# Eleven pairs and five down groups, with the operands made behind the output projection

## What was changed

The first chunk becomes a pair like the others (N_GU is 11, so 22 pairs), the down projection has five Winograd groups, and only one chunk is left for the ordinary form at the end. The operands are no longer normalised before the products: they are made of h times the gain, tile by tile, while the output projection runs, and the inverse root of each row multiplies the gate (before the sigmoid) and the gated product instead. h goes through a buffer of two tiles to DRAM. The sums of squares and the spreading of the root to rows are put among the products of the first pair. VectorE makes the first two of four weight sums of each pair but the first.

```diff
-N_GU = FCH - 1
+N_GU = FCH
-GROUPS = (N_GU - 2) // 2
+GROUPS = (N_GU - 1) // 2
 # TensorE: removed, the ordinary first chunk
-            tile(T_FFN, bank_a, 0, ALL, hg_hi, hg_lo, ready=hg_lo_ready, between=sum_squares)
-            tile(T_FFN + 1, bank_b, 1, ALL, hg_hi, hg_lo, between=spread_rows)
-            tile(T_FFN + 2, bank_a, 0, ALL, hg_hi, hg_lo)
-            tile_by_blocks()
-            for n in range(2, KD):
-                for r in range(2):
-                    down_first(n, r)
 # TensorE: in pair(p)
+                    if p == 0 and i == 1:
+                        sum_squares()      # 18 matmuls of one column, 9 before
+                    if p == 0 and i == 4:
+                        spread_rows()
 # TensorE: at the end
-                for f in range(2):
-                    mm = last_down(i, f)
+                last_down(i)
 # VectorE: operands during the output projection
+            for k in range(KH):
+                add_x(k)
+                first_sum(k)
+                op_low(B11, k)
+            for k in range(KH - 1):
+                add_x(KH + k)
+                other_sums(k)
+                op_low(T1, k)
+                op_low(B21, k)
+                op_low(T2, k)
+            for j in (T3, B22, T4):
+                for k in range(KH - 1):
+                    op_low(j, k)
+            add_x(KD - 1)
+            other_sums(KH - 1)
+            for j in (T1, T2, B21, T3):
+                op_low(j, KH - 1)
+            mean_square(psum[:, 4, 0:TT])
+            op_low(B22, KH - 1)
+            op_low(T4, KH - 1)
+            inverse_root(2, diag2)
 # VectorE: the root on the gate, three quarters (the fourth with its copy out of PSUM)
+            def scale_gate(q, c):
+                dve.wait_ge(c_taken, 8 * c + q)
+                tt_(at_quarter(gs, q), at_quarter(gs, q), row_quarter(q), MUL).then_inc(gate_scaled, 1)
 # VectorE: two weight sums of the next pair, called once in gate_take and once in up_take
+            def next_sums(p):
+                a11, _, a21, a22 = [raw_piece(1 - p % 2, m, h) for m in range(2) for h in range(2)]
+                dve.wait_ge(pair_in[1 - p % 2], 32 * (p // 2 + 1))
+                dve.wait_ge(piece_lo, 7 * (p - 1) + 3)
+                dve.wait_ge(sums_ready, 4 * p)
+                tt_(sum1[:, :], a21, a22, ADD).then_inc(sums_ready, 1)
+                dve.wait_ge(sums_ready, 4 * p + 1)
+                tt_(sum2, sum1[:, :], a11, SUB).then_inc(sums_ready, 1)
 # VectorE: the root on the gated product, in up_take
-                dve.wait_ge(sig_used, 4 * c + 4)
+                for q in (C11, C22, C12, C21):
+                    dve.wait_ge(sig_used, 4 * c + q)
+                    tt_(at_quarter(gs, q), at_quarter(gs, q), row_quarter(q), MUL).then_inc(f_scaled, 1)
+                if p + 1 < N_PAIR:
+                    next_sums(p + 1)
 # GpSimd: in pair_low(p), gone for all pairs but the first
-                pool.tensor_tensor(sum1[:, :], a21, a22, ALU.add).then_inc(sums_ready, 1)
-                pool.tensor_tensor(sum2, sum1[:, :], a11, ALU.subtract).then_inc(sums_ready, 1)
 # ScalarE: after output tile n
+                act.activation(raw_halves(n), htmp[:, n % 2, :].rearrange("p (h t) -> p h t", h=2), ACT.Copy,
+                               scale=gains[:, 1, n:n + 1]).then_inc(raw_ready, 1)
 # SyncE: h tiles through a buffer of two
+            def load_h(n):
+                if n >= 2:
+                    sp.wait_ge(h_out, 16 * (n - 1))
+                    sp.wait_ge(raw_ready, n - 1)
+                    sp.wait_ge(sq_ready, n - 1)
+                sp.dma_start(htmp[:, n % 2, :], xT[n * P:(n + 1) * P, :]).then_inc(xt_in[n], 16)
...
```

More of the change, by code:

```diff
@@ L241, in sq_adds, with low_tile, high_tile, raw_halves @@
         def sq_adds(b):
[L243 to L256, removed]
-        def raw_tile(j, k):
-            ap, k0 = [h for h in halves(raw_a, raw_b, j) if h[1] <= k][-1]
-            return ap[:, k - k0, :]
+            return KD - 2 + 5 * b
+        LOW_SLOT = {B11: 0, T1: 1, T2: 2, B21: 3, T3: 4, B22: 5, T4: 6}
+        def raw_tile(j, k):
+            return raw_at[:, 4 * LOW_SLOT[j] + k, :]
+        def low_tile(j, k):
+            return low_of[:, 4 * LOW_SLOT[j] + k, :]
+        def high_tile(j, k):
+            return hi_a[:, 4 * j + k, :] if j < T3 else hi_b[:, 4 * (j - T3) + k, :]
+        def raw_halves(n):
+            i = n if n < KH else 12 + n - KH
+            step = 24 if n < KH else 8
+            return raw_at[:, i:i + step + 1:step, :]
         def couple(q):
@@ L713, in _, with tile @@
         def _(pe):
-            def tile(t, banks, slot, terms, hi, lo, ready=None, between=None):
+            def tile(t, banks, slot, terms, hi, lo, ready=None, freed=None):
                 if not (isinstance(t, int) and t < 2):
@@ L726, in tile @@
                                            start=(i == 0 and step == 0), stop=(i == len(terms) - 1 and step == 2))
-                    if between is not None:
-                        between(i)
+                    if freed is not None and i in (1, 3, 5):
+                        mm.then_inc(freed, 1)
                 mm.then_inc(tile_done, 1)
@@ L1074, in _ @@
                 if i in (0, 4):
[L1075 to L1078 removed]
+                    pe.wait_ge(wt_lo_ready, 1 + i // 4)
+                last_down(i)
                 if i >= KD and i % KD == 0:
@@ L1274, in _, with squares, raw_h @@
                 glu(n, n % 2, landed(S_OUT + n - 6))
-            def squares(n, i0, src):
+            def squares(n):
+                src = htmp[:, n % 2, :]
                 if n >= 3:
-                    act.wait_ge(sq_used, i0 + n - 2)
+                    act.wait_ge(sq_used, n - 2)
                 act.activation(sq[:, n % 2, :] if n else sq_sum[:, :], src, ACT.Square).then_inc(sq_ready, 1)
-            for n in range(KD):
-                split(S_OUT + n + 2, n % 2, landed(S_OUT + n + 2), T_OUT + n + 1)
+            def raw_h(n):
@@ L1315, in op_high @@
                 else:
[L1316 to L1319 removed]
+                    act.wait_ge({T1: t1_ready, T2: t2_ready, T3: t3_ready, T4: t4_ready}[j], k + 1)
+                if j in (T3, B22, T4):
+                    act.wait_ge(x_freed, {T3: 1, B22: 2, T4: 3}[j])
@@ L1414, in down_high, with out_tile @@
                 act.activation(down_hi(g, j), down_raw(g, j), ACT.Copy).then_inc(down_hi_ready, 1)
-            act.wait_ge(tile_done, T_FFN + 4)
-            for j in (B11, T1, T3, T2):
-                op_high(j)
-            pair_high(0, 0)
-            pair_high(0, 1)
-            op_high(B21)
-            op_high(B22)
-            pair_high(0, 2)
-            pair_high(0, 3)
-            op_high(T4)
-            for c in range(N_GU - 1):
+            def out_tile(n):
+                if n < KD - 2:
+                    split(S_OUT + n + 2, n % 2, landed(S_OUT + n + 2), T_OUT + n + 1)
+                else:
+                    pair_high(0, 2 * (n - KD + 2))
+                    pair_high(0, 2 * (n - KD + 2) + 1)
+                raw_h(n)
+                squares(n)
+            for n in range(KH):
+                out_tile(n)
+                op_high(B11, n)
+                op_high(T1, n)
+            for n in range(KH, KD - 1):
+                out_tile(n)
+                op_high(B21, n - KH)
+                op_high(T2, n - KH)
+            for j in (T3, B22, T4):
+                for k in range(KH - 1):
+                    op_high(j, k)
+            out_tile(KD - 1)
+            op_high(T2, KH - 1)
+            k = KH - 1
+            gate_phase(0, (((op_high, B21, k), (op_high, T3, k)), ((op_high, B22, k), (op_high, T4, k), (root, 2)), ()))
+            up_phase(0)
+            for c in range(1, N_GU - 1):
                 gate_phase(c)
@@ L1470, in _ @@
                 if o == OUTS - 4:
-                    for k in range(4):
+                    for k in range(2):
                         last_f_high(k)
                 if o == OUTS - 2:
-                    for f in (1, 0):
-                        for half in range(2):
-                            last_high(f, half)
+                    for half in range(2):
+                        last_high(half)
             def chunk_root(b):
@@ L1543, in low, with first_sums @@
                                    ALU.subtract).then_inc(piece_lo, 1)
+            def first_sums():
+                a11, _, a21, a22 = [raw_piece(1, m, h) for m in range(2) for h in range(2)]
+                pool.wait_ge(pair_in[1], 32)
+                pool.tensor_tensor(sum1[:, :], a21, a22, ALU.add).then_inc(sums_ready, 1)
+                pool.wait_ge(sums_ready, 1)
+                pool.tensor_tensor(sum2, sum1[:, :], a11, ALU.subtract).then_inc(sums_ready, 1)
             def pair_low(p):
@@ L1584, in duo_low @@
                     pool.tensor_tensor(duo_low_at(d, i), raw, duo_hi(7 * d + i), ALU.subtract).then_inc(piece_lo, 1)
-            for p in range(N_PAIR):
+            first_sums()
```

(19 more changed lines are left out.)

512 lines of the change are left out of this document (186 added, 326 removed).

## What the kernel has to compute

```python
merged = sigmoid(gate_ssm) * a_out + sigmoid(gate_pool) * p_out
h = h + merged @ w_out
n2 = rmsnorm(h, g_ffn)            # h * rsqrt(mean(h*h) + eps) * g_ffn
h = h + (silu(n2 @ w_ffn_gate) * (n2 @ w_ffn_up)) @ w_ffn_down
y = rmsnorm(h, g_final)
```

## The kernel as it stood

| What | Value |
|---|---|
| Median of three runs | 1264.2 us |
| Profiled execution, own time | 1260.13 us |
| Span of the profile | 1258.3 us |
| PE busy | 1225.0 us (97%) |
| DVE busy | 748.6 us (59%) |
| ACT busy | 430.8 us (34%) |
| POOL busy | 655.3 us (52%) |
| DMA | 135.03 MB, mean 107 GB/s |

### One profiled run, no edit

The page is one execution under the profiler, slowest core; times in us unless marked ns, Lnnn a source line. Parts: engine busy times, 40 slices in busy tenths (PEclk is TensorE's granted clock), DMA queues, the critical chain, the costliest instruction groups (busy, mean ns, idle before and its releaser), DMA issues.

```text
span 1258.3 us, 20883 instructions
## 1 busy us (share of the span) xinstructions
PE 1225.0 (97%) x8798; PEld 1215.2 (97%) x8798; DVE 748.6 (59%) x909; ACT 430.8 (34%) x599; POOL 655.3 (52%) x391
## 2 busy tenths in 40 slices
PE   7999999999999999998999999999999999999997
PEld 7999999999999999998999999999999999999997
DVE  6795798828645533349943232436443479997635
ACT  5613311425212222314433333444334443334221
POOL 2312112111222225513887787878887799898631
PEclk9999999999999999998999999999999999999998
DMA  9269522154153451113322152313222263214003
GB/s 328 90 148 173 112 87 73 52 124 161 55 182 123 149 174 50 43 43 98 141 70 77 60 171 69 95 44 101 85 86 70 92 250 137 103 53 152 34 27 112
DMA packets 141030, 135.03 MB, mean 107 GB/s; under 512 B 10480, under 2 KB 121200, under 8 KB 140944
## 3 DMA queue, kind: packets, MB, share of 16 engines
q1 hardware_dynamic: 139792, 133.74, 34.9%
q10 hardware_dynamic: 1152, 0.06, 0.1%
HBM read 97.94 MB, written 32.57 MB: 104 GB/s over the span
## 4 chain that ended last, share of the span: by engine, by line
PE 78%; DVE 13%; issue 4%; DMA 1%; ACT 1%; POOL 1%; SPq 0%; DVEq 0%; ACTq 0%; POOLq 0%
PE psum L724 32%; PE psum L954 30%; PE psum L1006 8%; PE psum L1034 4%; DVE acc L1613 2%; DVE S L1613 2%; DVE low_b L1613 1%; DVE low_a L1613 1%; PE psum L744 1%; DVE sc_a L1613 1%; DVE raw_a L1613 1%; DVE sc_b L1613 1%; DMA f_raw<-f_scratch 1%; DMA xs<-in_x_turned 1%; PE psum L836 1%
## 5 line engine op out<-in xcount | busy, mean ns | idle before, releaser
L1503 POOL TENSOR_TENSOR w_lo<-stage,w_hi 128x1024 fp32r<-128x1024 f32 (+1 forms) x50 | 121.3, 2427 | 427.8 <-ACT w_hi L1094 416.6
L954 PE MATMUL psum<-op_hi,w_hi 128*128 128x264 f32 x1064 | 216.8, 285 | 0.7 <-POOL w_lo L1542 0.4
L954 PE MATMUL psum<-op_hi,w_lo 128*128 128x264 f32 x1064 | 215.1, 283 | 0.0
L954 PEld LDWEIGHTS psum<-op_hi,w_hi 128*128 128x128 f32 x1064 | 164.4, 189 | 1.2 <-issue 0.6
L954 PEld LDWEIGHTS psum<-op_hi,w_lo 128*128 128x128 f32 x1064 | 165.1, 189 | 0.0
L724 PE MATMUL psum<-x_hi,w_hi 128*128 128x352 f32 x720 | 155.0, 324 | 1.1 <-DVE UP L1613 0.6
L724 PE MATMUL psum<-x_hi,w_lo 128*128 128x352 f32 x720 | 154.3, 323 | 0.0
L724 PE MATMUL psum<-x_lo,w_hi 128*128 128x352 f32 x720 | 154.3, 323 | 0.0
L954 PE MATMUL psum<-low_a,w_hi 128*128 128x264 f32 x684 | 138.9, 285 | 0.0
L724 PEld LDWEIGHTS psum<-x_hi,w_hi 128*128 128x128 f32 x720 | 121.5, 188 | 2.1 <-issue 1.0
L724 PEld LDWEIGHTS psum<-x_lo,w_hi 128*128 128x128 f32 x720 | 121.9, 188 | 0.0
(11 more groups left out here) (372 smaller groups left out, 2613.5 us busy)
## 6 DMA issues: line engine op xcount, KB each, us to landing
stage<-in_w_in SPq DMA_DIRECT2D x22, 512.0 KB, 4.2
stage<-in_w_ffn_up SPq DMA_DIRECT2D x22, 512.0 KB, 4.8
f_scratch<-gs SPq DMA_DIRECT2D x40, 264.0 KB, 2.1
f_raw<-f_scratch SPq DMA_DIRECT2D x5, 2112.0 KB, 8.2
pair_y<-in_w_ffn_gate SPq DMA_DIRECT2D x20, 512.0 KB, 5.2
stage<-in_w_ffn_down SPq DMA_DIRECT2D x10, 512.0 KB, 4.1
pair_y<-in_w_ffn_down SPq DMA_DIRECT2D x10, 512.0 KB, 4.3
xs<-in_x_turned SPq DMA_DIRECT2D x8, 528.0 KB, 7.5
```

What stands on the lines that cost most here:

```text
L954: mm = pe.matmul(out[:, b, :], w[:, slot, k * P:(k + 1) * P], x[:, b * HB:(b + 1) * HB], start=(first and k == 0 and step == 0), stop=(k = ...
L1503: pool.tensor_tensor(to[:, slot, 0:cols], stage[:, slot, 0:cols], hi[:, slot, 0:cols], ALU.subtract).then_inc(lo_ready, 1)
```

## Timing with the edit

Slower: a run takes 0.63% more time than it did.

| What | Before | After |
|---|---|---|
| Median of five runs | 1261.3 us | 1269.5 us (1269.24 to 1270.95) |
| Ratio, 95% interval | | 1.0063 (1.0048 to 1.0079) |
| Profiled execution, own time | 1260.13 us | 1269.24 us |
| Span of the profile | 1258.3 us | 1267.4 us |
| Mean granted clock of TensorE | 0.993 | 0.983 |

A forecast was written before the change was run, and what follows sets the result against it. TensorE was taken to bound the kernel; 10.5 us from matmuls plus 7.4 at the old junction, less 2, 5 and 1.3, gave near 10 us, so 1253 us, between 1243 and 1264.

The forecast's parts named there:

- The new junction: Between output projection and first pair: would cost 1 to 2 us, the eighth tile's chain running during the first two products.
- The sums of squares: At the seam between output projection and first pair: would take nine more matmuls, within the 1 to 2 us there.
- The old junction: Stretch around the old ordinary chunk: removing its 4.4 us wait and roughly 3 us of slow clock gives back 7.4 us.
- A column: Matmul price on TensorE: about 0.417 ns a column, from two pairs filling each 37 us window of the pair stage.
- the net: Matmuls alone: 84.5 us removed, 37.0 us added by two pairs and 37.0 us by one down group, giving back 10.5 us.
- The down group: Down projection: one more group of four outputs adds 37.0 us of matmuls and about 1.3 us of accumulation waits.
- The tail: Last stage: VectorE, GpSimd and waits for the root would lose about 5 of the 21 us there.
- VectorE has room in the pair stage: Pair stage: eleven more VectorE operations per two pairs, some 12 us onto 14 to 20 of 37 us, still fit.
- The rival that had VectorE full in each chunk: Eleven chunks also making down operands: TensorE waits 2 us in each, time about 1275 us; slower was given 0.11.

## Looking back

### Why the prediction was wrong

The prediction said 1253 us, 10 us faster; the kernel took 1269.5 us, 8 us more than before. **The main cause is the order of VectorE's work where the output projection ends and the products begin.** Nine low halves (subtractions that make the low part of operand tiles), 10.03 us of work that nobody needed yet, stood ahead of the add of the eighth output tile, on which the second product of the first pair depends. TensorE waited 9.2 us, its clock fell from 2.4 to 1.2 GHz and stayed there for 12 us of the work behind. With the nine moved behind the eighth tile's chain, and nothing else, the ratio to the kernel before went from 1.0063 to 0.9998 (interval 0.9983 to 1.0012). With a few more moves in VectorE's order alone, which took the wait away, it went to 0.9972 (0.9957 to 0.9986), 12.6 us of span, of which 11.5 us lie in the first pair; the median was 1256.9 us, inside the range that was given.

Point by point:

- *The new junction (the seam between output projection and first pair) costs 1 to 2 us.* This is the step that failed. It took the chain of the eighth tile to run "while the first two products run". The diff showed nine low halves ahead of the eighth add in VectorE's order, and they were counted as made during the output projection. They ran behind it, from 528.21 us on, for 10.03 us, while the products that could hide them ended at 534.4 us, 5.7 us after they began. The first pair took 41.7 us, 21.3 us more than each of the others: 9.2 us of wait, some 6 us by which half the clock stretched the matmuls between 543.6 and 555.5 us, about 4 us for 36 one-column matmuls at their full-clock price of 0.11 us, and 2 us for the rest, the spreading of the root included. All of these but the wait are estimates from the timeline. With VectorE's order mended and the wait at 0.15 us the pair still took 30.2 us, 9.8 more than the others: about 4 us of one-column matmuls, 2.3 us for spreading the root to rows and 1.2 us of wait in front of it, and some 2 us of slow clock. So the work itself was also priced too low.
- *The sums of squares take nine more matmuls.* The number was right: 18 for 9, each of which stands in the trace as two instructions of one column, so 36 in a row where there were 18. What they cost at half clock was not in the sum. With 32 of the 36 left out the time fell by 0.5% of the kernel (1.0013 against 1.0063), but the wait and the fall of the clock remained. In the change the wait starts the slow stretch and they lengthen it; with the wait taken away, the same 36 in a row still brought the clock to 0.54 and 0.89 in two windows of 3 us.
- *The old junction gave back 7.4 us.* Right in kind, too small in size. The ordinary chunk took 81.8 us; three of its matmuls of 352 columns follow each other in 0.48 us, so its 152,064 columns are worth 69.1 us, and 12.7 us of it were loss.
- *A column costs 0.417 ns.* Too low: two pairs were taken to fill a window of 37 us in which TensorE was always busy, and they don't fit into it. 20 pairs took 409.6 us, 0.46 ns a column. Both sides of the balance grow by this, the matmuls removed to 92.1 us (by the 0.48 us for three of 352 columns) and those added to 81.6, and the net stays at 10.5 us.
- *The down group adds 37.0 us and 1.3 us of waits.* It added 47.7 us (219.6 against 171.9). A quarter of the old down stage is 43.0 us. Most of the other 4.7 us is laid to the entry, the second seam: the last chunk's four multiplications by the root, 6.95 us, stood behind three low halves that each had to wait, and TensorE waited 5.8 us at the first output. Leaving the four out took 3.9 us off the span, 2.3 of them in the 20 outputs. With them first, and the next differences later, the 20 outputs took 213.3 us where the change took 219.4, in a kernel that had the first junction's order mended too; in another with the same two moves they took 217.3, and why the two differ stays open.
- *The tail loses 5 of 21 us.* Right: by the measured price the matmuls removed there are worth 23 us, the stage gave back 18.0, and 5 were lost.
- *VectorE has room in the pair stage.* Right: TensorE was busy for 370.0 of 370 us between 590 and 960 us, at 20.43 us a pair. VectorE was busy for 22.7 us of 37, where it had 14.1 and 20.3 before; 12 us more were forecast. The rival that had VectorE full in each chunk, sharing time with GpSimd, didn't occur, and with the two weight sums back on GpSimd the time didn't fall (1.0075, interval 1.0054 to 1.0095). The sharing did show at the junction: the first four of the nine low halves, beside GpSimd, took 1.8 us each, the last five, with GpSimd idle, 0.7 us.

So the sign was missed mostly at the two seams: about 19 us of the first weren't in the sum (21.3 against 2), partly hidden by the 5.3 us that the old junction gave back beyond the estimate, and the down stage took 9.4 us more than forecast (47.7 against 38.3), half of it the plain length of four outputs (43.0) and half, by this reckoning, the entry. With the order at both seams mended the kernel took 1255.8 us, 0.9941 of the kernel before (0.9925 to 0.9958), some 6 to 7 us faster. Most of what was to be gained by the change is there, and its order at the seams spent it.

### What to carry to other kernels

When work moves in front of or behind another stage, write down each engine's list of operations at the seam in order and time the first thing that the next stage waits for; work that is only needed later goes behind it, however idle the engine looked. A busy share of 59% says nothing of this, since VectorE was late by one list of nine operations in one place. A wait of TensorE is to be priced with the slow stretch behind it, and a load or a sum brought forward at one seam has to be followed to the next place where the same engine stands.

### What the runs showed of the hardware

- The clock fell to 1.2 GHz with hardly a wait. With a wait of 0.15 us in front of the 36 one-column matmuls in one block it was 0.54 and 0.89 of full in two windows of 3 us, from 539 to 545 us. With the one-column matmuls in parts between the passes, TensorE stood for 0.65 us in the window from 535 to 538 us, and the clock was 0.50 from 538 to 550, where the matmuls of 264 columns between the parts ran at half speed too; this came in the profiled execution and, by the mean clock, in three of ten. Behind these short waits the profile shows TensorE as busy all the time, so a busy PE is no sign of a full clock. The Trainium skill, TensorE: Matmul & The Clock Gate, section What's actually happening, says that "the default state is throttled, and activity releases the throttle"; the traces agree in that in each of these stretches the clock came back while matmuls of 264 columns ran. What counts as activity the runs don't settle.
- A one-column matmul with its own weights took 0.11 us from start to start at full clock (in the block behind the wait of 0.15 us) and 0.21 us at half (from 544.5 us on in the change).
- VectorE is slower beside GpSimd. Of the nine low halves of 128 x 528 in the change, the first four, from 528.21 us on, ran beside GpSimd operations and took 1.79 or 1.80 us each; the last five, from 535.07 us on with GpSimd idle, took 0.69 or 0.70 us. The four multiplications of the same size at the second seam took 1.74 us each beside GpSimd. So work brought forward into a stretch where GpSimd is busy can take two and a half times as long.
